# The opening and the token loop of a decoder step in one block: the first tokens run beside the last projections

## What was changed

Both blocks become one. Of the z projection, column tile 0 stays in the opening; the three others are six half steps that stand at 0.65, 1.45, ... 4.65 in the order of tokens. The late queries' norm (two halves) stands at 0.2 and 1.2, the write of the queries at 6.5 and that of z at 7.5. The first twelve V gathers stand at steps 8 to 11, where they stood at 6 to 11. Tile 1 begins at 4.5, where it began at 3.0, and its engines wait for what the block's end made sure of. The pace of tile 1's choice goes from 0.58 to 0.55 tokens a step.

```diff
-BEGINS = (-160.0, 3.0, 118.0, 244.0)
+BEGINS = (-160.0, 4.5, 118.0, 244.0)
-CHOOSE_PACE = (0.55, 0.58, 0.78, 0.78, 1.2)
+CHOOSE_PACE = (0.55, 0.55, 0.78, 0.78, 1.2)
...
 def program(nc, a):
         small_buffers(m)
         opening_buffers(m, Space(arena, late.at, bottom))
-        opening(m)
         running_buffers(m, Space(arena, late.at, ARENA - NFIN * (P + NS)))
         running(m)
...
 def arrived(m, eng, n):
+    if n == 1:
+        after_opening(m, eng)
     if n:
...
+def after_opening(m, eng):
+    sem = m["sem"]
+    m["fs"].wait(eng, 1, "resid", 0)
+    eng.wait_ge(sem("b_out"), taken(late_number("z", 3)))
+    eng.wait_ge(sem("b_unit"), 2)
+    eng.wait_ge(sem("b_spilled_gk"), 16 * (NT - 1))
+    for name in ("gq", "gv"):
+        eng.wait_ge(sem("b_spilled_" + name), 16 * (NT - 2))
+    eng.wait_ge(sem("tails_saved"), 64)
...
 def sample_pool(m, pool):
...
     for k in range(RU):
         gather_u(m, pool, k)
+    yield QUERIES_OUT
     pool.wait_ge(sem("b_unit"), 2)
     spill("gq", lb["conv"]["q"], 2)
+    yield Z_OUT
     pool.wait_ge(sem("b_out"), taken(late_number("z", 3)))
     spill("z", lb["raw"][1][:, :, 3:], 2)
-    pool.wait_ge(sem("b_spilled_gk"), 16 * (NT - 1))
-    for name in ("gq", "gv"):
-        pool.wait_ge(sem("b_spilled_" + name), 16 * (NT - 2))
-    pool.wait_ge(sem("s_wkv_out"), 32)
-    pool.wait_ge(sem("s_ssm_out"), 64)
...
 def late_pe(m, pe):
     def project_late(g):
         for ct in range(4):
-            yield late_at(g, ct)
+            if g != "z" or ct == 0:
+                yield late_at(g, ct)
             for h in range(2):
+                if g == "z" and ct:
+                    yield Z_AT + Z_STEP * (2 * ct - 2 + h)
                 number = slab_number(0, h, g)
...
 def late_act(m, act):
     def take(g):
         for ct in range(4):
-            yield late_at(g, ct) + LATE_CT[g] * 0.95
+            yield late_at(g, ct) + LATE_CT[g] * 0.95 if g != "z" or ct == 0 else Z_AT + Z_STEP * (2 * ct - 0.5)
...
 def unit_queries(m, dve):
     for half in range(2):
+        yield UNITS_AT[half]
         h = slice(2 * half, 2 * half + 2)
...
-def opening(m):
...
-            clear_small(m, dve)
-            unit_queries(m, dve)
-            sp.wait_ge(sem("x1_saved"), 16 * SAVES)
-            sp.wait_ge(sem("e_zeroed"), 2)
-            for k in (0, GROUP):
-                load_parts(m, sp, k)
-            sp.wait_ge(sem("spilled"), m["spills"])
+def spill_sp(m, sp):
...
+def first_parts_sp(m, sp):
+    yield -0.5
+    sp.wait_ge(m["sem"]("x1_saved"), 16 * SAVES)
+    sp.wait_ge(m["sem"]("e_zeroed"), 2)
+    for k in (0, GROUP):
+        load_parts(m, sp, k)
+    sp.wait_ge(m["sem"]("spilled"), m["spills"])
...
 def clear_small(m, dve):
+    yield -1.0
...
-V_FIRST = [(RU, 0), (RU, 1), (RU, 2)] + [(RU + i // 2, i) for i in range(3, 12)]
+V_FIRST = [(8, i) for i in range(4)] + [(9 + (i - 4) // 3, i) for i in range(4, 12)]
+QUERIES_OUT, Z_OUT = 6.5, 7.5
+Z_AT, Z_STEP, UNITS_AT = 0.65, 0.8, (0.2, 1.2)
...
 def experts_pe(m, pe):
     def add_rows(k, h):
                 if 0 < n < NT:
                     pe.wait_ge(sem("e_ff"), n)
+                elif n == 0:
+                    pe.wait_ge(sem("b_out"), taken(late_number("z", 3)))
                 begin(n)
...
     pe.wait_ge(sem("e_zeroed"), 3)
+    pe.wait_ge(sem("sel_taken"), 2)
...
 def running(m):
     with nc.Block() as block:
         @block.vector
         def _(dve):
...
+            in_turn(recur_r_dve(m, dve, 0), recur_g_dve(m, dve, 0), bonus_dve(m, dve), front_dve(m, dve, 0), sample_dve(m, dve), late_dve(m, dve),
+                    choose_dve(m, dve, front_at(0, "choose"), d, 0), clear_small(m, dve), unit_queries(m, dve),
-            in_turn(experts_dve(m, dve), *(s(m, dve, n) for n in later for s in (recur_r_dve, recur_g_dve, front_dve)),
+                    experts_dve(m, dve), *(s(m, dve, n) for n in later for s in (recur_r_dve, recur_g_dve, front_dve)),
...
```

More of the change, by code:

```diff
@@ L2200, in late_sp, with spills @@
     sp.wait_ge(out, 64)
-def opening(m):
-    nc, a, sem, ps = (m[k] for k in ("nc", "a", "sem", "ps"))
-    ready, d = sem("r_ready"), front(m, 0)
+def spills(m):
     early = dict(A=m["Gp"], R=m["mix"][:, 0:4], B=m["aa"], K=m["mix"][:, 4:8], V=m["mix"][:, 8:12], gg=m["gg"], bonus=m["scr"], x=m["xT"])
     m["spills"] = 16 * (len(early) * (NT - 1) + 2)
[L2210 to L2223, removed]
-            sp.wait_ge(sem("x1_saved"), 16 * SAVES)
-            sp.wait_ge(sem("e_zeroed"), 2)
-            for k in (0, GROUP):
-                load_parts(m, sp, k)
-            sp.wait_ge(sem("spilled"), m["spills"])
[L2230 to L2252, removed]
-            clear_small(m, dve)
-            unit_queries(m, dve)
[L2256 to L2259, removed]
@@ new lines, in spills @@
+    return early
+def spill_sp(m, sp):
+    sem, early = m["sem"], spills(m)
+    for n in range(1, NT):
+        for name, src in early.items():
+            if name == "bonus":
+                continue
+            sp.dma_start(fin_rows(m, n, name, KD if name == "x" else 4), src[:, :, n * P:n * P + tokens(n)]).then_inc(sem("spilled"), 16)
+    sp.wait_ge(sem("bon_out"), 4)
+    for n in range(1, NT):
+        sp.dma_start(fin_rows(m, n, "bonus"), early["bonus"][:, :, n * P:n * P + tokens(n)]).then_inc(sem("spilled"), 16)
+    sp.dma_start(fin_rows(m, NT - 1, "gq", QT)[:, :, P:], m["convA"][:, :, P:NA]).then_inc(sem("spilled"), 16)
+    sp.dma_start(fin_rows(m, NT - 1, "z")[:, :, P:], m["zA"][:, :, P:NA]).then_inc(sem("spilled"), 16)
@@ L2702, in running @@
     later = range(1, NT)
+    ready, d = sem("r_ready"), front(m, 0)
+    spills(m)
     with nc.Block() as block:
@@ L2705, in _ @@
         def _(sp):
-            in_turn(experts_sp(m, sp), *(s(m, sp, n) for n in later for s in (fin_sp, front_sp, store_sp) if (s, n) != (fin_sp, 1)), states_sp(m, sp), rows_sp(m, sp))
+            spill_sp(m, sp)
+            in_turn(front_sp(m, sp, 0), store_sp(m, sp, 0), late_sp(m, sp), first_parts_sp(m, sp),
+                    experts_sp(m, sp), *(s(m, sp, n) for n in later for s in (fin_sp, front_sp, store_sp) if (s, n) != (fin_sp, 1)), states_sp(m, sp), rows_sp(m, sp))
         @block.gpsimd
         def _(pool):
-            in_turn(experts_pool(m, pool))
+            pool.tensor_copy(m["identb"], const(m, "ident")).then_inc(ready, 1)
+            pool.tensor_copy(m["eyes"], const(m, "eye64").unsqueeze(1).to_broadcast([P, HR, 64])).then_inc(ready, 1)
+            in_turn(recur_r_pool(m, pool), sample_pool(m, pool), experts_pool(m, pool))
+            pool.wait_ge(sem("s_wkv_out"), 32)
+            pool.wait_ge(sem("s_ssm_out"), 64)
         @block.scalar
         def _(act):
-            in_turn(experts_act(m, act), *(s(m, act, n) for n in later for s in (recur_r_act, recur_g_act, front_act)),
+            act.wait_ge(ready, 7)
+            in_turn(recur_r_act(m, act, 0), recur_g_act(m, act, 0), front_act(m, act, 0), sample_act(m, act), late_act(m, act),
+                    choose_act(m, act, front_at(0, "choose"), d, 0),
+                    experts_act(m, act), *(s(m, act, n) for n in later for s in (recur_r_act, recur_g_act, front_act)),
                     *(choose_act(m, act, front_at(n, "choose"), front(m, n), n) for n in later),
@@ L2719, in _ @@
         def _(dve):
-            for k in ("recur_steps", "front_steps", "choose_steps"):
-                m[k] = Steps(dve, m[k].sem, m[k].n)
-            in_turn(experts_dve(m, dve), *(s(m, dve, n) for n in later for s in (recur_r_dve, recur_g_dve, front_dve)),
+            m["recur_steps"], m["front_steps"], m["choose_steps"] = (Steps(dve, sem(k)) for k in ("r_step", "f_step", "e_choose"))
+            dve.memset(m["ST"], 0.0).then_inc(ready, 1)
+            dve.memset(m["S"], 0.0).then_inc(ready, 1)
+            dve.memset(m["b0"]["TF"], 0.0).then_inc(ready, 1)
+            dve.tensor_copy(m["oS"][:, 0:4], m["G"][:, :, NP:T]).then_inc(ready, 1)
+            dve.tensor_copy(m["oS"][:, 4:8], m["kk"][:, :, NP:T]).then_inc(ready, 1)
+            dve.wait_ge(ready, 7)
+            in_turn(recur_r_dve(m, dve, 0), recur_g_dve(m, dve, 0), bonus_dve(m, dve), front_dve(m, dve, 0), sample_dve(m, dve), late_dve(m, dve),
+                    choose_dve(m, dve, front_at(0, "choose"), d, 0), clear_small(m, dve), unit_queries(m, dve),
+                    experts_dve(m, dve), *(s(m, dve, n) for n in later for s in (recur_r_dve, recur_g_dve, front_dve)),
                     *(choose_dve(m, dve, front_at(n, "choose"), front(m, n), n) for n in later),
@@ L2727, in _ @@
         def _(pe):
-            in_turn(experts_pe(m, pe), *(s(m, pe, n) for n in later for s in (recur_r_pe, recur_g_pe, front_pe)),
+            pe.wait_ge(ready, 7)
+            in_turn(recur_r_pe(m, pe, 0), recur_g_pe(m, pe, 0), bonus_pe(m, pe), front_pe(m, pe, 0), sample_pe(m, pe), late_pe(m, pe),
+                    experts_pe(m, pe), *(s(m, pe, n) for n in later for s in (recur_r_pe, recur_g_pe, front_pe)),
```

## The computation

```python
def decoder_layer(x, ...):
    mix, st = time_mix(x, ...)          # p = h @ w_in; both branches; q, k, v, z, gates; @ w_out
    x1 = layer_norm(DN_ALPHA * x + mix, ...)
    ff = peer_ffn(x1, ...)
    return layer_norm(DN_ALPHA * x1 + ff, ...), st

def peer_ffn(x, wq, subkeys, u_tab, v_tab):
    ...                                  # top 16 x 16 product keys: expert (T, 128), gate (T, 128)
    hpre = jnp.einsum('tkd,td->tk', u_tab[e_b], x_b)
    return jnp.einsum('tk,tkd->td', g_b * jax.nn.gelu(hpre, approximate=False), v_tab[e_b])
```

## The kernel as it stood

| engine or transfers | busy us | share of the span |
| --- | --- | --- |
| TensorE matmul (PE) | 1617.8 | 76% |
| VectorE (DVE) | 1320.4 | 62% |
| GpSimd (POOL) | 1023.0 | 48% |
| ScalarE (ACT) | 388.1 | 18% |
| gather queue (q0) | 554.47 MB | 67.3% of 16 DMA engines |
| other main queue (q1) | 156.24 MB | 21.1% of 16 DMA engines |

### One profiled run, no edit

How to read it: one execution, slowest core, us unless ns; L and a number is a source line. 1 busy time by engine, 2 the same in 40 slices (tenths; PEclk the granted TensorE clock), 3 DMA queues, 4 the chain that set the end, 5 groups by cost and what they waited for, 6 DMA issues and landing times. The chain is left out here.

```text
span 2130.4 us, 32117 instructions
## 1 busy us (share of the span) xinstructions
PE 1617.8 (76%) x12821; PEld 963.6 (45%) x12821; DVE 1320.4 (62%) x2966; ACT 388.1 (18%) x725; POOL 1023.0 (48%) x1095
## 2 busy tenths in 40 slices
PE   7998889897998785599878655979876556656555
PEld 7887776764566552066655301656553001100000
DVE  4286268586554468875545677655457865776744
ACT  1332423241221012123301201322012001100001
POOL 0000030005555455665555566755555777777774
PEclk9999989997999996599999755999997555555555
DMA  9214286556999999999999999999999999999997
GB/s 251 76 50 138 101 207 196 195 176 248 342 387 406 403 401 408 370 373 399 405 404 401 398 404 378 376 405 390 404 400 405 393 391 407 406 406 403 406 407 285
DMA packets 253830, 713.61 MB, mean 335 GB/s; under 512 B 29179, under 2 KB 77782, under 8 KB 252778
## 3 DMA queue, kind: packets, MB, share of 16 engines
q0 software_dynamic: 152016, 554.47, 67.3%
q1 hardware_dynamic: 99016, 156.24, 21.1%
q10 hardware_dynamic: 2650, 0.85, 0.2%
HBM read 692.66 MB, written 18.91 MB: 334 GB/s over the span
## 5 line engine op out<-in xcount | busy, mean ns | idle before, releaser
L2577 DVE CUSTOM_DVE_ANT_0 arena<-arena,ps 128x1024 f32<-128x1024 f32 x520 | 634.6, 1220 | 519.8 <-PE ps L2641 265.0
L2478 POOL DMA_INDIRECT arena<-peer_u_dram,arena x520 | 502.9, 967 | 470.0 <-DVE arena L2577 377.8
L2525 POOL DMA_INDIRECT arena<-peer_v_dram,arena x520 | 491.0, 944 | 162.7 <-issue 151.0
L2641 PE MATMUL ps<-arena 48*128 48x512 bf16 x1040 | 261.6, 497 | 347.1 <-DVE arena L2577 334.8
L2672 PE MATMUL ps<-arena 128*32 128x512 f32 x2080 | 391.9, 837 | 35.3 <-DMA arena<-peer_v_dram,arena 35.1
L2641 PEld LDWEIGHTS ps<-arena 48*128 48x128 bf16 x1040 | 53.6, 97 | 654.9 <-DVE arena L2577 578.8
L1317 PE MATMUL ps<-arena 128*128 128x128 f32 (+1 forms) x2048 | 276.5, 293 | 26.4 <-DMA arena<-w_in_dram 13.1
L1317 PEld LDWEIGHTS ps<-arena 128*128 128x128 f32 x2048 | 255.8, 202 | 84.4 <-issue 64.3
L2621 ACT ACTIVATE arena<-arena 128x4 f32<-128x4 f32 x130 | 26.9, 207 | 916.0 <-DVE arena L2577 915.8
L1311 PE MATMUL ps<-arena 128*128 128x128 f32 (+1 forms) x1024 | 138.1, 292 | 18.5 <-DMA arena<-peer_wq_dram 8.1
L1311 PEld LDWEIGHTS ps<-arena 128*128 128x128 f32 x1024 | 127.2, 201 | 49.2 <-issue 37.6
(11 more groups left out here) (382 smaller groups left out, 1816.8 us busy)
## 6 DMA issues: line engine op xcount, KB each, us to landing
arena<-w_in_dram SPq DMA_DIRECT2D x40, 1024.0 KB, 10.6
arena<-peer_wq_dram SPq DMA_DIRECT2D x32, 1024.0 KB, 13.4
arena<-w_out_dram SPq DMA_DIRECT2D x16, 1024.0 KB, 9.3
arena<-w_in_dram SPq DMA_DIRECT2D x30, 512.0 KB, 4.0
arena<-peer_u_dram,arena POOLq DMA_INDIRECT x520
arena<-peer_v_dram,arena POOLq DMA_INDIRECT x520
arena<-w_branch_a_dram SPq DMA_DIRECT2D x8, 1024.0 KB, 9.4
arena<-w_branch_b_dram SPq DMA_DIRECT2D x8, 1024.0 KB, 9.4
```

Of the source, the lines that this page charges most:

```text
L2478: pool.indirect_dma_start(m["arena"][:, at:at + D], None, m["a"]["peer_u"][0], offsets(m, k)).then_inc(m["sem"](f"e_u{k % RU // UB}"), 16)
L2525: pool.indirect_dma_start(e["V"][j % RV], None, a["peer_v"][0], offsets(m, j)).then_inc(v_in[j % RV // BATCH], 16)
L2577: dve.tensor_tensor_reduce(u, u, ps[:, 0:2, :], 1.0, 0.0, ALU.mult, ALU.add, e["hp"][:, c:c + 1]).then_inc(sem("e_h"), 1)
L2641: mm = pe.matmul(ps[:, h, :], e["pick"][r, i:i + 1].to_broadcast([3 * GROUP, P]), e["xp"][r, g % 2, :], start=True, stop=True)
```

## Timing with the edit

Run time went up by 0.58%.

The changed kernel takes 2145.68 us (median of eight runs, 2142.17 to 2150.83), the kernel before in the same comparison 2134.32 us. The ratio is 1.0058 (95% interval 1.0043 to 1.0073): about 12 us slower. The profiled execution took 2149.17 us and its records span 2146.8 us.

The account below looks back on a forecast made before the run. Transfers bind from 560 us on, so only the stretch ahead can gain; gains of 3 to 5 us against losses of 2 to 5 us gave 2134 us, no change that counts, with a range of 2124 to 2145 us.

Parts of the forecast that it names:

- What bounds: From 560 us on DMA transfers bind at 404 GB/s; a gain must come from the stretch ahead.
- Where token 0 and z end: Token 0 starts near 488.5 us instead of 505.53; z ends near 514 instead of 497.6; V rows begin near 518.
- The step that failed: V stream starts 10 us later, with eight gathers' worth of transfers then owed; losses of 2 to 5 us together.
- The gain: Token 0 starts once its U rows land; tokens 0 to 5 end about 3.5 us earlier; gains 3 to 5 us.
- Tile 1's place: Tile 1 moving back by 1.5 tokens changes the order more than the sum; no size of its own given.
- The rival named: TensorE idles between spread tokens, clock halves, last z half steps take 5.2 us each: 2143 us; chance of slower 0.31.

## Afterwards

### Why the prediction was wrong

The prediction was 2134 us, no change that counts, with a range up to 2145 us. The time was 2145.68 us, 12 us above the kernel before.

**The main cause.** The loss lies in the order of GpSimd's program: the gathers of the U rows, which each token's product on VectorE needs, stand behind the write of the late queries, the write of z (the last of the late projections), and the first gathers of V rows, which are needed only later. In the changed kernel the gather of token 8 is issued at 522.60 us, though its buffer had been free since token 2 ended at 508.8, and that of token 9 at 529.93. Token 8 then waits 10.46 us, as rows are awaited in pairs of tokens, and TensorE 13.11 us for a step of tile 1 behind token 8. With the write of z and the V gathers put behind the U gathers of the first thirteen tokens, and everything else of the change left, the kernel took 2129.91 us, ratio 0.9992 (0.9971 to 1.0012) in place of 1.0058 (1.0043 to 1.0073): some 14 us came back. What the write of z and what the V gathers hold was not measured apart. From 490 to 600 us the kernel with that order moved 35.2 MB (GB/s times the length of each stretch), the kernel before 35.3 and the changed kernel 29.2; the 6.0 MB take 15 us at the 404 GB/s that the kernel before reaches from 560 to 600 us. The other kernels that were timed fit in roughly, as their openings differ by up to 5 us: the four that moved 30 to 32 MB in that stretch took 1.0052 to 1.0086 of before, the three with 34 to 34.5 took 0.9981 to 1.0024, and the one with 37.4 took 0.9963.

**What bounds (right).** The prediction said that transfers bind from 560 us on and that a gain must come from the stretch ahead. The delay of token 18 against the kernel before (18.6 us) is nearly that of the last token (18.1 us). In some traces of other variants part is given back on the way: with the gathers of tokens 8 and 9 alone moved ahead, 12.1 us at token 18 became 7.6 at the end.

**Where token 0 and z end (right in kind, sizes off).** Token 0 was forecast for 488.5 us and ran at 492.99; z's end for 514 and the first V gather for 518, which came at 519.9 and 524.88. Part is an opening 2.9 us longer in that execution; part is the landing of U rows, 6.95 us from the first issue (486.04) to the product, where the forecast had some 5.4 and did not count that the rows are awaited in pairs. Part is TensorE: the first two half steps of z took 8.05 us in place of 5.2, in a stretch with a granted clock of 0.66 of full speed, between its two levels (1.2 and 2.4 GHz), after TensorE had idled for 6.6 us. All six took 20.96 us, against 15.65 in the kernel before.

**The step that failed.** The prediction's losses were 2 to 5 us, from "the V stream starts 10 us later, and eight gathers' worth of transfers is then owed". V rows were the wrong rows to count. In the kernel before, with its first V gathers moved so late that the first went at 527.45 us, the time was 0.9981 of before (0.9962 to 1.0000): late V rows cost nothing there, since no token's product needs its V rows. In the changed kernel with only GpSimd's order altered the first V gather went at 526.32 us, and the loss was gone too. The product of token 8 needs its U rows, and the prediction did not follow the U gathers through GpSimd's program, where they stand in turn with the writes. The write of z, before which GpSimd idled 10.16 us until z was there, held the gather of token 8, and four V gathers held that of token 9. This order cost the 14 us that came back, where 2 to 5 were forecast. The Trainium skill says in "PSUM — Partial Sum Buffer", section "Engine vs sequencer instructions", that the queues of ScalarE, VectorE and GpSimd are strict first in, first out; the trace agrees, on GpSimd, where token 8's gather went only behind the write of z (522.60 us), and on VectorE, where tile 1's step waited behind token 8 until 537.51.

**The gain (not reached by this order).** The prediction took gains of 3 to 5 us, with tokens 0 to 5 ending 3.5 us earlier. Token 5 ran 1.9 us later than before (517.15 against 515.21 us). A gain was there to take: the merged block with the old order inside (z and the norm ahead of token 0, the writes ahead of token 6's gather, V gathers and tile 1 at their old places) took 0.9963 of before (0.9944 to 0.9982), 8 us. So the order inside the block costs about 20 us by the ratios. Some 14 of them came back with GpSimd's order alone; the other 6 (0.9992 against 0.9963, with intervals that overlap) are not clear of noise, and no run gives them a cause.

**Tile 1's place (not settled).** The prediction said that it changes the order more than the sum. Alone in the kernel before it made 1.0015 (0.9994 to 1.0036), and put back in the changed kernel it gave 1.0063 (1.0039 to 1.0087), no gain. In the traces tokens 12 to 18 took 17.1 to 17.2 us wherever tile 1 begins at 3.0 (four traces), and 20.6 to 23.4 wherever it begins at 4.5 (seven). With tile 1's place alone changed, 6.2 us of delay at token 18 were 2.1 at the last token. A loss of about 3 us in time is possible, and not shown.

**The rival named (wrong mechanism).** The way to slower was a halved clock that makes the last half steps of z take 5.2 us each and so delays the V rows to 526 us, with 2143 us. The granted clock did fall and slowed three of the six half steps, but not the last two, which took 2.85 us each at a granted clock of 1.00. V rows did begin near then and the time was near that. But with GpSimd's order changed, V rows as late (526.32 us) came with no loss. So the number came near by chance: what late z cost here went by the U rows, which the rival did not name.

**Why single undoings failed.** With z moved up alone the kernel took 1.0081 of before, with the norm moved ahead alone 1.0086: either write, with the V gathers behind it, is enough to hold the U gathers, which token 8 showed in both (waits of 6.37 and 10.69 us). With the gathers of tokens 8 and 9 alone moved ahead it took 1.0052: those of 11 to 13 then stood between the V gathers and token 12 waited. With z and norm both ahead of token 0 it took 1.0024 (1.0003 to 1.0046). V gathers from step 8 still stood ahead of token 9's rows there and token 8 waited 6.52 us, but it ran 6.2 us ahead of the kernel before all the same; what was lost against before was lost between tokens 12 and 18 (23.3 us in place of 17.2), with 187 GB/s from 540 to 560 us, and its cause was not tested. Whether the first two (1.0081 and 1.0086) are slower than the whole change (1.0058) at all is open: their intervals overlap with its own.

### What to carry to other kernels

When work moves in front of a loop's first steps, follow every engine's program in order, the one that issues transfers above all: a write that waits for late work holds each gather behind it, however early the gather's own buffer is free. Rank gathers by what the next step needs, not by bytes: here U rows feed the very next tokens, and in the kernel before V rows could start 17 us later, counted from token 0, at no cost. If undoing one part changes nothing, two parts may each hold the same queue; keep the moved work and change the queue's order instead.

### What the runs showed of the hardware

A gather's record on GpSimd is short and says little of when its rows can be used: token 9's took 0.93 us from 529.93 us, and the product that waited for it started at 536.25, 6.3 us after the issue, among V gathers. The Trainium skill says in "Perfetto Trace Analysis", section "DMA Instruction — SWDGE (GPSIMD)", that such a record ends when the descriptors are written and not when the data has moved; the trace agrees, by 5.4 us here.

Executions of one kernel differ: over twelve runs the changed kernel with only GpSimd's order altered spread from 2125.41 to 2140.17 us, so differences of 5 us between single profiles mean little.
